# Retention values of two heads in one pass of 512 weight columns

**Trace summary.** One profiled execution on the slowest core, in us unless ns is written; L12 is line 12 of the kernel. 1 busy time (PEld: TensorE's weight loads), 2 busy tenths in 40 slices (PEclk: granted clock), 3 DMA queues, 4 the chain that ended last, 5 costly groups with the idle time before them and its releaser, 6 DMA issues.

```text
span 2998.8 us, 50585 instructions
## 1 busy us (share of the span) xinstructions
PE 2980.6 (99%) x20282; PEld 2510.0 (84%) x20282; DVE 1542.6 (51%) x2179; ACT 1103.5 (37%) x1665; POOL 1591.3 (53%) x1911
## 2 busy tenths in 40 slices
PE   9999999999999999999999999999999999999998
PEld 7877777788898888988888898888988888888887
DVE  5467787434557776731343274435612442383635
ACT  4454444334442323432433343323433333342323
POOL 6423223357448677544445566656454445565654
PEclk9999999999999999999999999999999999999999
DMA  4211111233227677222222223222223222222222
GB/s 175 85 44 41 49 48 59 92 140 127 99 92 263 256 252 263 83 91 99 86 82 84 99 85 109 89 99 96 80 93 111 77 76 91 93 92 99 99 96 73
DMA packets 91752, 319.54 MB, mean 107 GB/s; under 512 B 10096, under 2 KB 14320, under 8 KB 91264
## 3 DMA queue, kind: packets, MB, share of 16 engines
q1 hardware_dynamic: 84256, 301.34, 28.3%
q10 hardware_dynamic: 7264, 14.98, 1.4%
HBM read 312.32 MB, written 3.93 MB: 105 GB/s over the span
## 4 chain that ended last, share of the span: by engine, by line
PE 96%; DVE 2%; issue 1%; POOL 1%; ACT 0%; DMA 0%; POOLq 0%; DVEq 0%; ACTq 0%; SPq 0%
PE bank L787 26%; PE bank L791 25%; PE bank L788 25%; PE bank L1054 2%; PE bank L780 2%; PE bank L781 2%; PE bank L782 2%; PE bank L1065 1%; PE bank L1073 1%; PE bank L1580 0%; PE bank L1579 0%; PE bank L1566 0%; PE bank L1581 0%; PE bank L1564 0%; PE bank L1565 0%
## 5 line engine op out<-in xcount | busy, mean ns | idle before, releaser
L718 POOL TENSOR_TENSOR w_lo<-w_raw,w_hi 128x256 fp32r<-128x256 f32 x1864 | 1542.8, 862 | 1095.0 <-ACT w_hi L1649 1081.8
L787 PE MATMUL bank<-act,w_hi 128*128 128x512 f32 (+1 forms) x3776 | 1423.8, 377 | 5.0 <-DVE act L2309 2.1
L791 PE MATMUL bank<-act,w_lo 128*128 128x512 f32 (+1 forms) x3776 | 1402.0, 371 | 0.0
L788 PE MATMUL bank<-act,w_hi 128*128 128x512 f32 (+1 forms) x3776 | 1401.1, 371 | 0.0
L787 PEld LDWEIGHTS bank<-act,w_hi 128*128 128x128 f32 x3776 | 712.1, 189 | 136.9 <-issue 9.7
L791 PEld LDWEIGHTS bank<-act,w_lo 128*128 128x128 f32 x3776 | 712.0, 189 | 122.7
L788 PEld LDWEIGHTS bank<-act,w_hi 128*128 128x128 f32 x3776 | 712.7, 189 | 113.9
L1649 ACT CAST w_hi<-w_raw 128x1024 fp32r<-128x1024 f32 x468 | 486.8, 1047 | 446.8 <-DMA w_raw<-in_weights 184.9
L1657 ACT ACTIVATE arena<-bank 128x512 f32<-128x512 f32 (+1 forms) x177 | 104.3, 593 | 427.9 <-PE bank L791 411.3
L736 POOL TENSOR_TENSOR stats<-stats,exponent 128x8 f32<-128x8 f32 (+2 forms) x39 | 47.0, 1206 | 307.2 <-DVE stats L2615 150.0
L2307 DVE TENSOR_TENSOR act<-tmp,act 128x512 fp32r<-128x512 f32 (+1 forms) x164 | 136.5, 832 | 101.4 <-ACT act L1676 96.3
(11 more groups left out here) (298 smaller groups left out, 2634.1 us busy)
## 6 DMA issues: line engine op xcount, KB each, us to landing
w_raw<-in_weights SPq DMA_DIRECT2D x469, 512.0 KB, 3.2
arena<-in_ada SPq DMA_DIRECT2D x96, 512.0 KB, 4.3
arena<-in_strips ACTq DMA_DIRECT2D x8, 448.0 KB, 3.6
arena<-in_x ACTq DMA_DIRECT2D x1, 2048.0 KB, 10.4
y_scratch<-tmp ACTq DMA_DIRECT2D x7, 256.0 KB, 2.0
arena<-y_scratch ACTq DMA_DIRECT2D x1, 1792.0 KB, 8.0
arena<-in_x SPq DMA_DIRECT2D x3, 512.0 KB, 7.4
arena<-in_lora_w ACTq DMA_DIRECT2D x8, 128.0 KB, 2.2
```

The costliest lines, as they stand in the source:

```text
L718: ins = nc.gpsimd.tensor_tensor(w_lo[:, k, cols], w_raw[:, u % RAWS, cols], w_hi[:, k, cols].bitcast(F32), ALU.subtract)
L787: nc.tensor.matmul(o, wh, xh, start=first, stop=False)
L788: nc.tensor.matmul(o, wh, xl, start=False, stop=False)
L791: mm = nc.tensor.matmul(o, wl, xh, start=False, stop=last)
```

**Old kernel.**

| | before |
|---|---|
| time, median of 3 (lowest to highest) | 3000.92 us (3000.29 to 3002.25) |
| span of the profiled execution | 2998.8 us |
| TensorE matmul busy | 2980.6 us (99%) |
| TensorE weight load busy | 2510.0 us (84%) |
| VectorE, ScalarE, GpSimd busy | 1542.6 (51%), 1103.5 (37%), 1591.3 us (53%) |
| chain of waits, share of TensorE | 96% |
| matmuls of value tiles, 128 x 256 | 3 x 256, on L780, L781 and L782 |

**Computes.**

```python
proj = h @ w_in
u_f, q, k, v, g, a_f, a_r = jnp.split(proj, offsets, axis=-1)
...
qh = rotary(q.reshape(B, S, RET_HEADS, RET_DK)) * (RET_DK ** -0.5)
kh = rotary(k.reshape(B, S, RET_HEADS, RET_DK))
vh = v.reshape(B, S, RET_HEADS, RET_DV)
fwd = chunk_retention(qh, kh, vh, decay_logs(DECAY_OFFSET_FWD), strict=False)
bwd = flip(chunk_retention(flip(qh), flip(kh), flip(vh), decay_logs(DECAY_OFFSET_BWD), strict=True))
y = fwd + bwd
mu = jnp.mean(y, axis=-1, keepdims=True)
var = jnp.mean(jnp.square(y - mu), axis=-1, keepdims=True)
y = (y - mu) * lax.rsqrt(var + EPS)
y = y * jax.nn.silu(g)
```

**Change tried.** The values of heads 0 and 1, and of heads 2 and 3, are made in one stage of four token-major tiles of 512 columns. The stage stands where the even head's values stood. ScalarE centres both heads' halves of each tile, the even head's into `RV`, the odd head's into `RV_NEXT`, which lies in the gate buffer. For an odd head there is no value stage: once the output of the even head is made, ScalarE takes the high part from `RV_NEXT`, and VectorE later the low part. A wait of TensorE for the values' evacuation is gone.

```diff
--- before.py
+++ after.py
@@ -215,7 +215,8 @@
         for h in range(XH):
             p.plain(f"ret_q{l}_{h}", "w_in_2", l, 1024 + 256 * h, 2)
             p.plain(f"ret_k{l}_{h}", "w_in_2", l, 2048 + 256 * h, 2)
-            p.token_major(f"ret_v{l}_{h}", "w_in_2", l, 3072 + 256 * h, 256, TC)
+            if h % 2 == 0:
+                p.token_major(f"ret_v{l}_{h}", "w_in_2", l, 3072 + 256 * h, 512, TC)
             p.plain(f"ret_g{l}_{h}", "w_in_2", l, 4096 + 256 * h, 2)
         p.split(f"ret{l}", "A2", 8, f"fourier_out{l}")
         p.gated(f"ret_out{l}", ("w_in_2", l, 6144, "A1"), ("w_ret_2", l, 0, "A2"), 8)
@@ -425,7 +426,8 @@
         STRIP = take(896)
         RG = take(2, S)
         RY = take(2, S)
-        ret_shift = take(TC)
+        ret_shift = take(2 * TC)
+        RV_NEXT = arena[:, 2 * KT * S:2 * KT * S + TC * 256].rearrange("p (a b) -> p a b", b=256)
         RQ_HI, RK_HI = acts["YA"][:, 0], acts["YA"][:, 1]
         RV_HI = squares_r[:, :, :]
         RP_HI = acts["A2"][:, :, KT - 2:KT, :]
@@ -1569,7 +1571,6 @@
                         head_tiles(hd + 1, "q")
                     else:
                         gate_tile(f"ret_out{l}", f"n1_{l}", 0)
-                    all_evacuated(pe, f"ret_v{l}_{hd}")
                     pe.wait_ge(sem("ret_low"), 5 * n + 5)
                     if hd:
                         pe.wait_ge(sem("tmp_ready"), splits[f"ret{l}"][0] + 2 * hd)
@@ -1597,7 +1598,7 @@
                         gate_tile(f"ret_out{l}", f"n1_{l}", 1, range(KT // 2, KT))
                     pe.wait_ge(sem("ret_copied"), 2 * n + 2)
                     spread(banks[6])
-                    if hd + 1 < XH:
+                    if hd + 1 < XH and hd % 2:
                         head_tiles(hd + 1, "v")
                 gated_stage(f"ret_out{l}", f"n1_{l}", f"ret{l}", 2)
                 closing(f"out{l}", f"m{l}", f"n2_{l}")
@@ -2162,21 +2163,28 @@
                 gates(plan.gates[f"fourier_out{l}"][0])
 
                 def take_values(hd):
+
                     if XH * l + hd:
                         act.wait_ge(sem("ret_y"), 2 * (XH * l + hd))
                     t0 = stages[f"ret_v{l}_{hd}"][0]
+                    last = tiles[t0]["blocks"][-1][0]
                     for t in range(t0, t0 + TC):
                         c = t - t0
-                        src = banks[bank_of(t)][:, 0:256]
-                        cast_to(tiles[t0]["blocks"][-1][0] + min(c, 2))
+                        cast_to(last + (0, 1, 1, 2)[c])
                         tile_done(act, t)
-
-                        done(nc.scalar.activation(RV[:, c, :], src, ACT.Copy, scale=-1.0 / 256,
-                                                  accum_out=ret_shift[:, c:c + 1]), "ret_meant", wait=True)
-                        nc.scalar.activation(RV[:, c, :], src, ACT.Identity, bias=ret_shift[:, c:c + 1]).then_inc(
-                            sem(f"bank_free{bank_of(t)}"), 1)
+                        for i, values in enumerate((RV, RV_NEXT)):
+                            src, shift = banks[bank_of(t)][:, 256 * i:256 * (i + 1)], ret_shift[:, TC * i + c:TC * i + c + 1]
+                            done(nc.scalar.activation(values[:, c, :], src, ACT.Copy, scale=-1.0 / 256, accum_out=shift),
+                                 "ret_meant", wait=True)
+                            ins = nc.scalar.activation(values[:, c, :], src, ACT.Identity, bias=shift)
+                        ins.then_inc(sem(f"bank_free{bank_of(t)}"), 1)
                     evacuated(act, t0 + TC - 1)
                     done(nc.scalar.copy(RV_HI, RV), "ret_high")
+
+                def take_next_values(hd):
+
+                    act.wait_ge(sem("ret_y"), 2 * (XH * l + hd))
+                    done(nc.scalar.copy(RV_HI, RV_NEXT), "ret_high")
 
                 def rotated_high(hd, i, dst, src):
 
@@ -2220,7 +2228,10 @@
                         for t in range(*stages[f"ret_k{l}_{hd + 1}"]):
                             follow(t)
                         rotated_high(hd + 1, 0, RQ_HI, RQ)
-                        take_values(hd + 1)
+                        if hd % 2:
+                            take_values(hd + 1)
+                        else:
+                            take_next_values(hd + 1)
                         rotated_high(hd + 1, 1, RK_HI, RKY)
                     for d in range(2):
                         high(splits[f"ret{l}"][0] + 2 * hd + d)
@@ -3112,7 +3123,7 @@
 
                     n = 5 * (XH * l + hd)
                     rest(n + 1, RQ_LO, RQ, RQ_HI)
-                    rest(n + 2, RV_LO, RV, RV_HI)
+                    rest(n + 2, RV_LO, RV_NEXT if hd % 2 else RV, RV_HI)
                     rest(n + 3, RK_LO, RKY, RK_HI)
 
                 dve.wait_ge(sem("ret_tables"), 32 * (l + 1))
```

**Predicted.** TensorE was taken to bound the retention, so time is its matmuls' issue plus new waits: -5.2 us for wider matmuls, +7.5 and +0.4 us for waits, about +3 us, giving 3003.5 us, range 2998.5 to 3008.5 us.

**After the run.** Change in run time: +0.4%.

The changed kernel takes 3013.92 us (median of 5 runs, 3010.7 to 3016.14) for 3001.06 us before (5 runs): 12.9 us more, ratio 1.004, interval 1.0029 to 1.0052. It is slower by 0.4%. The prediction was 3003.5 us with a range that ended at 3008.5 us.

The account below looks back on a forecast made before the run.

Parts of the forecast that it names:

- The wide matmuls save 5 to 5.5 us: Value stages: two (23.2 us) become one of 21.8 us, about 1.4 us saved for each of four pairs.
- The low parts of the odd heads come late, 7.5 us in all: Scores from head 0 to 1 and 2 to 3: new TensorE wait of 1.4 to 2.2 us, four times.
- a quicker case: Odd heads' low parts: the last three operations run at 1.22 us each, ready at 1481.7 us.
- The pace of before: Odd heads' low parts: after 1476.5 us, two take 1.4 us and three more 4.6 us, ready at 1482.5 us.
- A slack of 1.0 us from head 1 to 2 is used up, with 0.2 us of wait, twice: Head 2's scores: ScalarE centres two heads, one more turn of about 1.0 us, perhaps 0.2 us wait, twice.
- the sum "-5.2 + 7.5 + 0.4, about +3 us": Whole retention: wider matmuls save 5.2 us, odd heads' waits add 7.5, head 2's waits 0.4; effects nearly cancel.
- The way to slower that the prediction named: Odd heads: GpSimd slows VectorE, ScalarE's high parts late, 3.5 us waits, 3010 us; slower by over 0.2%: chance 0.15.

**Why the prediction was wrong.**

**Main cause.** At the scores of heads 1 and 3 in both layers TensorE now idles 2.1 to 2.9 us for VectorE's low parts, and behind many of these waits its clock falls to half, for some 3 to 7 us. With two of the three low parts moved into VectorE's idle time ahead of the keys' rotation, and nothing else changed, the kernel took 2996.7 us instead of 3013.9: 17 us back, and 4 us under the kernel before.

**The wide matmuls save 5 to 5.5 us: right.** The first value stage of 96 x 512 took 21.85 us for two of 11.5 to 11.6 before; over the four pairs 5.2 us. A matmul of 256 columns starts every 0.120 us and one of 512 every 0.227. That is a constant of 13 ns beside 106.7 and 213.3 ns of columns at 2.4 GHz, and the change saves it 384 times (384 x 13.3 ns = 5.1 us). The Trainium skill, "TensorE: Matmul & The Clock Gate", section "Wait — 56ns, not 53.3ns?", has such a constant per matmul too, 2.5 ns; here the traces show 13 ns, and they decide.

**The low parts of the odd heads come late, 7.5 us in all: right in kind, too small in size.** The prediction had them ready 13.1 us after the gate tiles begin, at 1482.5 us on the old trace; the new trace has 13.2. But it averaged that with a quicker case, in which each low part takes 1.22 us, to a wait of 1.9 us. The starts were late by 2.37, 3.16, 2.38 and 2.37 us, 10.3 us. The quicker case did not come: GpSimd is at the next weights just then, and VectorE's 1.22 us operation takes 1.64 beside it. The Trainium skill, "SBUF — State Buffer", section "SBUF: two separate sides", names a pair of ports that these two share; the trace agrees, where of three like subtractions the first, begun 0.2 us ahead of GpSimd's, took 1.23 us and the two behind it, begun with GpSimd at work, 1.64. At head 3 of layer 0 the start was later still, as all three took about 1.65 us there and began 0.3 us later. The old trace already had 1.65 us for all three at that head, and the quicker case at none, but the prediction read one head and took it four times. The pace of before, read head by head, gives about 9.2 us, an estimate: 2.2 us three times, and 2.2 + 0.43 at head 3.

**A slack of 1.0 us from head 1 to 2 is used up, with 0.2 us of wait, twice: right in kind, too small.** The scores of head 2 started about 0.5 us late in either layer of this trace, 1.1 us with what follows; in other traces of the same kernel one or both of these waits are missing.

**The step that failed: the sum "-5.2 + 7.5 + 0.4, about +3 us".** A wait of TensorE was taken to cost its own length, and the clock behind it was put at nothing; it costs more. Behind idle times of 2.1 and 2.9 us, where the clock fell, 24 matmuls took 7.2 to 8.4 us for 5.6. In three traces of the changed kernel (one of them with 384 unused matmuls at its end) 7 of the 12 waits were followed by such a fall. So were all four waits of 3.4 to 4.0 us that four useless additions on VectorE put into the kernel before, which took 24.1 us more for it: 15.5 us are late starts and 8.4 us the slower matmuls behind them. Of the four waits of 0.4 us that were left with only the queries' low part made early, none was. With nine unused matmuls in each gap the scores started no earlier, but no clock fell, and the kernel took 3005.9 us, for 3013.5 on the same chip without them: 7.6 us less with 8 us more work. So the falls cost up to 7.6 us of the median. Part of that may be the stretch ahead of the retention: DMAs landed in 3.2 us with the filling and in 3.7 without, and in the profiled executions of the two, 4.3 us of 7.8 are clock and 3.5 us lie ahead of the retention. The Trainium skill, "TensorE: Matmul & The Clock Gate", section "What's actually happening", says that TensorE's clock is gated by how busy it has lately been, 1.2 GHz when idle and 2.4 GHz when busy; the traces agree, with starts 0.43 or 0.23 us apart.

**The way to slower that the prediction named** was the same chain slipping to waits of 3.5 us each, for 3010 us. The chain slipped less than that (2.4 to 3.2 us), and yet the time was higher, as that sum had no term for the clock either.

**Not foreseen: a later start of the retention.** In the changed kernel the weight DMAs landed in 3.7 us, for 3.2, from the start of the program on, and the first value stage began 2.0 and 3.6 us later in its two traces, although the operations up to there are the same. This is worth about 1 us at the median, an estimate from the kernel with two low parts made early: its net of wide matmuls and remaining waits is -4.8 us, and it measured -3.9 us. The cause was not found: 384 unused matmuls at the end of the program went with 3.2 us, but so did 36 in the gaps, and with the 384 the first value stage was still 1.5 us late.

Together: -5.2 for the columns, +11.4 for late starts, about +1 for the later start of the retention, and the rest of 12.9, some 5.7 us, for falls of the clock. That rest is no measurement; the falls in the three traces came to 1.6, 4.5 and 6.6 us.

**What to carry to other kernels.**

Work of the bounding engine also covers the chains of the other engines; before shortening or moving a stage, add up the chain behind it with nothing in front, and compare it with the work that is left. Then look for links of that chain that don't need the newest input: here two of three subtractions could run in idle time, which turned 13 us lost into 4 us won. Count a wait of TensorE as more than its length: here 11 of 16 waits of 2.1 to 4.0 us idle cost 1.5 to 2.8 us more, at half clock, behind them.

**What the runs showed of the hardware.**

- The clock fell behind 7 of 12 idle times of 2.1 to 2.9 us, in the same places of one and the same schedule: once behind the first wait only, once behind the second and the fourth, once behind all four. It stayed at full speed behind four idle times of 0.4 us, and fell behind all four of 3.4 to 4.0 us. Nine matmuls of unused data in the gap held it at full speed.
- The same weight DMAs landed in 3.2 or 3.7 us (median) by build, on one chip and with the same bytes, also in the stretch ahead of any changed instruction.
- An addition of 128 x 512 on VectorE, 0.72 us alone, took 1.18 us beside GpSimd's subtractions. It goes both ways: GpSimd's subtraction of 128 x 256, 0.73 us alone, took 1.7 us beside VectorE's of 128 x 1024.
